# Order of the first transfers, a split preparation, and a third buffer of normed x tiles in a decoder layer

**Trace summary.** One profiled execution on the slowest core, in us unless ns is written; L12 is line 12 of the kernel. 1 busy time (PEld: TensorE's weight loads), 2 busy tenths in 40 slices (PEclk: granted clock), 3 DMA queues, 4 the chain that ended last, 5 costly groups with the idle time before them and its releaser, 6 DMA issues.

```text
span 1717.6 us, 29586 instructions; the slowest of 8 cores (1699.9 to 1717.6 us)
## 1 busy us (share of the span) xinstructions
PE 1572.3 (92%) x10436; PEld 919.1 (54%) x10436; DVE 655.0 (38%) x1108; ACT 530.6 (31%) x1061; POOL 220.8 (13%) x315
## 2 busy tenths in 40 slices
PE   2879899978988879999979999999999999999797
PEld 1445454545645456765435566666666666665343
DVE  2673533367554335555413342222222222222116
ACT  2544543464442234554313331111111111111005
POOL 1000000235335001111101000000000000001000
PEclk9999999999999999999989999999999999999999
DMA  9634232455967757887967425434434434437905
GB/s 234 203 88 65 34 50 37 86 106 114 172 124 160 154 132 119 155 144 143 170 126 118 79 44 119 74 58 72 74 59 71 74 60 71 74 60 151 236 1 221
DMA packets 93435, 186.08 MB, mean 108 GB/s; under 512 B 12240, under 2 KB 56400, under 8 KB 88400
## 3 DMA queue, kind: packets, MB, share of 16 engines
q0 software_dynamic: 39248, 116.41, 41.0%
q1 hardware_dynamic: 54048, 67.79, 12.8%
HBM read 274.67 MB, written 22.54 MB: 173 GB/s over the span
## 4 chain that ended last, share of the span: by engine, by line
PE 74%; DMA 9%; DVE 6%; ACT 5%; issue 4%; SPq 1%; DVEq 0%; POOL 0%; ACTq 0%; POOLq 0%
PE dps L617 70%; DMA xr<-x 3%; DMA wu<-wt 2%; DMA hgrn_s<-S0f 1%; DMA anat<-dcb 1%; DMA mv<-stg 1%; DMA S0f<-shgrn 1%; ACT xs L912 1%; DVE uph L1306 1%; DVE fb L1197 1%; DVE hT L1177 1%; DMA conv_p<-ufp_t 0%; PE aav L617 0%; PE asc L617 0%; ACT fs L929 0%
## 5 line engine op out<-in xcount | busy, mean ns | idle before, releaser
L617 PE MATMUL dps<-hT,wu 128*128 128x384 bf16 (+2 forms) x5376 | 938.9, 330 | 26.2 <-DVE ao L1358 11.0
L617 PEld LDWEIGHTS dps<-hT,wu 128*128 128x128 bf16 x5376 | 519.6, 99 | 384.7 <-issue 49.7
L1096 ACT ACTIVATE gt<-dps,cols 128x384 f32<-128x384 f32 x144 | 83.8, 582 | 464.3 <-PE dps L617 464.2
L1501 POOL DMA_DIRECT2D wu<-wt x132 | 71.4, 543 | 942.4 <-PE dps L617 893.3
L1431 DVE SCALAR_TENSOR_TENSOR tt<-gt,dps 128x384 f32<-128x384 f32 x96 | 53.3, 555 | 261.8 <-PE dps L617 261.8
L617 PE MATMUL dps<-wu,merged 128*128 128x512 bf16 x576 | 128.4, 385 | 11.2 <-DVE xr L1440 9.7
L617 PEld LDWEIGHTS dps<-wu,merged 128*128 128x128 bf16 x576 | 56.6, 99 | 82.9 <-issue 18.3
L1429 DVE SCALAR_TENSOR_TENSOR acc<-gt,dps 128x384 f32<-128x384 f32 x48 | 26.6, 555 | 145.7 <-PE dps L617 145.7
L617 PE MATMUL dps<-wu,hT 128*128 128x512 bf16 x288 | 66.8, 386 | 12.1 <-DMA wu<-wt 7.4
L617 PE MATMUL dps<-ob,wu 128*128 128x384 bf16 x384 | 70.3, 326 | 0.0
L617 PE MATMUL dps<-ao,wu 128*128 128x384 bf16 x384 | 70.3, 326 | 0.0
(11 more groups left out here) (196 smaller groups left out, 1572.5 us busy)
## 6 DMA issues: line engine op xcount, KB each, us to landing
wu<-wt POOLq DMA_DIRECT2D x132, 512.0 KB, 6.3
wu<-w_proj POOLq DMA_DIRECT2D x48, 256.0 KB, 5.8
xt<-x SPq DMA_DIRECT2D x9, 1024.0 KB, 12.5
xr<-x SPq DMA_DIRECT2D x9, 1024.0 KB, 24.4
y<-xr SPq DMA_DIRECT2D x9, 1024.0 KB, 3.9
xt<-xprev SPq DMA_DIRECT2D x8, 1024.0 KB, 6.1
S0f<-shgrn SPq DMA_DIRECT2D x32, 256.0 KB, 4.8
hgrn_s<-S0f SPq DMA_DIRECT2D x32, 256.0 KB, 4.4
```

The lines of the kernel that those rows point to most:

```text
L617: ins = e.matmul(out=out, lhsT=l, rhs=r, start=(i == 0), stop=(i == n - 1))
L1096: e.activation(out=gt[n % 2], in_=dps[bank_of[d_no[s]]][:, 0:384], func=AF.Tanh, scale=0.5, bias=cols[:, C_BGATE + i * 16 + f:C_BGATE + i ...
L1501: e.dma_start(out=view, in_=src).then_inc(sem, 16)
```

**Timings so far.**

| | before |
|---|---|
| median of three runs (lowest, highest) | 1720.45 us (1716.9, 1864.62) |
| profiled execution: time; span of its slowest core | 1719.16 us; 1717.6 us |
| spans of the eight cores | 1699.9 to 1717.6 us |
| TensorE matmul busy | 1572.3 us (92%) |
| VectorE, ScalarE, GpSimd busy | 655.0, 530.6, 220.8 us |
| share of the chain that ended last | TensorE 74%, DMA 9%, VectorE 6%, ScalarE 5% |

**Task.**

```python
h = rmsnorm(x, g_pre)
proj = h @ w_in            # 2048 -> c_val c_glu c_silu | hq hf hi hog | aq a_silu | gates
f = lb + (1 - lb) * sigmoid(hf)                    # branch B: gated recurrence
o, S_new = hgrn2_scan(hq, f, hi, S0)
pB = (rmsnorm(o) * silu(hog)) @ w_hgrn_out
pA = (silu(layernorm(dwconv(c_val * sigmoid(c_glu)))) * silu(c_silu)) @ w_conv_out
pC = (softmax_attention(aq, mk, mv) * silu(a_silu)) @ w_attn_out
y = rmsnorm(x + (gates(pA, pB, pC)) @ w_out, g_final)
```

**Change tried.** The steps NA run three tiles ahead of NT, with a third buffer xs, and within a round NT now comes ahead of NA. SyncE transfers the identity alone and the columns (gain, biases) behind the first x tile, the rest of the constants ahead of the seventh, and waits for the first two weight tiles before it issues the third x tile. GpSimd waits for the third x tile before it issues the fifth weight tile. The preparation of lbc and of the gate biases moves into a step I behind V(0, 4), and no engine but TensorE (for the identity) awaits a common end of the preparation.

```diff
-    put("NA", 0)
-    put("NA", 1)
+    for i in range(3):
+        put("NA", i)
     put("NT", 0)
     for j in range(9):
-        put("NA", j + 2)
         put("NT", j + 1)
+        put("NA", j + 3)
         put("V", 0, j)
+        if j == 4:
+            put("I")
     for j in range(6):
-        put("NA", j + 11)
         put("NT", j + 10)
+        if j < 5:
+            put("NA", j + 12)
...
-    xn = [... for i in range(2)]
+    xn = [Region(lo, lo + 4).at("xs%d" % i, (P, D), BF16) for i, lo in enumerate((181, 185, 202.5))]
...
# ScalarE, step NA
-                if i >= 2:
-                    e.wait_ge(nt_pe, i - 1)
+                if i >= 3:
+                    e.wait_ge(nt_pe, i - 2)
...
# ScalarE and VectorE: the lbc and gate bias operations move from ahead of all steps into step "I";
# VectorE there also waits for the rest of the constants and the two GpSimd memsets
-        await_all(e, END_INIT)
# VectorE, ahead of all steps
-        e.wait_ge(c_full, 32)
-        e.tensor_copy(out=ident_bf, in_=ident_f).then_inc(i_dve, 1)
...
+        e.wait_ge(ident_in, 16)
+        e.tensor_copy(out=ident_bf, in_=ident_f).then_inc(i_dve, 1)
# VectorE, step NT
+                if i == 0:
+                    e.wait_ge(cols_in, 16)
# GpSimd
-        for i in load_behind[-1]:
+        for n, i in enumerate(load_behind[-1]):
+            if n == 4:
+                e.wait_ge(x_in[2], 16)
             load(i)
+        e.wait_ge(c_in, 16)
# SyncE, loop over the 17 x tiles
             if i == 1:
-                e.dma_start(out=cols, in_=cols_d[:, :]).then_inc(c_full, 16)
-                e.dma_start(out=consts, in_=consts_d[:, :]).then_inc(c_full, 16)
+                e.dma_start(out=ident_f, in_=consts_d[:, K_IDENT:K_IDENT + P]).then_inc(ident_in, 16)
+                e.dma_start(out=cols, in_=cols_d[:, :]).then_inc(cols_in, 16)
+            if i == 6:
+                e.dma_start(out=consts[:, P:NCONST], in_=consts_d[:, P:NCONST]).then_inc(c_in, 16)
+            if i == 2:
+                for u in range(2):
+                    e.wait_ge(w_sem[u], 16)
```

More of the change, by code:

```diff
@@ L409, in build_program @@
     khp = [Region(181 + 2 * i, 183 + 2 * i).at("khp%d" % i, (P, 8, P), BF16) for i in range(4)]
-    xn = [Region(181 + 4 * i, 185 + 4 * i).at("xs%d" % i, (P, D), BF16) for i in range(2)]
+    xn = [Region(lo, lo + 4).at("xs%d" % i, (P, D), BF16) for i, lo in enumerate((181, 185, 202.5))]
     S0b = [Region(185 + i, 186 + i).at("S0b%d" % i, (P, 4, P), BF16) for i in range(2)]
@@ L533, in build_program @@
     gfin_in = S("gfin_in")
-    c_full, i_dve, i_act, i_pool = S("c_full"), S("i_dve"), S("i_act"), S("i_pool")
+    ident_in, cols_in, c_in, i_dve, i_act, i_pool = S("ident_in"), S("cols_in"), S("c_in"), S("i_dve"), S("i_act"), S("i_pool")
     MM = [0]
@@ L599, in c0n @@
         return 384 * b, (3 if b < 2 else 2)
-    END_INIT = [(i_dve, 9), (i_act, 3), (i_pool, 2), (c_full, 32)]
     SC = float(256) ** -0.5
@@ L644, in front @@
                 for k in range(KC):
-                    ins = e.transpose(out=tp[i % 2][:, k, :], in_=xn[i % 2][:, k * P:(k + 1) * P], identity=ident_bf)
+                    ins = e.transpose(out=tp[i % 2][:, k, :], in_=xn[i % 3][:, k * P:(k + 1) * P], identity=ident_bf)
                 ins.then_inc(nt_pe, 1)
@@ L890, in front @@
                 e.matmul(out=pss, lhsT=ones_bf, rhs=sq, start=True, stop=True).then_inc(R_pe, 1)
-        await_all(e, END_INIT)
+        e.wait_ge(i_dve, 6)
         for s in steps:
@@ L908, in front @@
                 e.wait_ge(x_in[i % 3], 16 * (i // 3 + 1))
-                if i >= 2:
-                    e.wait_ge(nt_pe, i - 1)
-                e.activation(out=xn[i % 2], in_=xt[i % 3], func=AF.Square, accum_out=g3[:, 0:1]).then_inc(n_act, 1)
+                if i >= 3:
+                    e.wait_ge(nt_pe, i - 2)
+                e.activation(out=xn[i % 3], in_=xt[i % 3], func=AF.Square, accum_out=g3[:, 0:1]).then_inc(n_act, 1)
                 e.wait_ge(n_act, 3 * i + 1)
@@ L916, in front @@
                 e.activation(out=g3[:, 2:3], in_=g3[:, 1:2], func=AF.Exp, scale=-0.5).then_inc(n_act, 1)
+            elif kind == "I":
+                e.wait_ge(i_dve, 7)
+                e.activation(out=lbc[:, 8:16], in_=lbc[:, 0:8], func=AF.Exp).then_inc(i_act, 1)
+                e.wait_ge(i_act, 1)
+                e.activation(out=lbc[:, 8:16], in_=lbc[:, 8:16], func=AF.Ln, bias=1.0).then_inc(i_act, 1)
+                e.wait_ge(i_act, 2)
+                e.activation(out=lbc[:, 8:16], in_=lbc[:, 8:16], func=AF.Exp, scale=-1.0).then_inc(i_act, 1)
+                e.wait_ge(i_dve, 9)
             elif kind == "V":
@@ L1154, in act_program @@
         nc.scalar.preload_act_table_set("natural_log_exp_and_others")
[L1155 to L1161, removed]
         for s in steps:
@@ L1170, in front @@
                 e.wait_ge(n_act, 3 * i + 3)
-                e.tensor_scalar(out=xn[i % 2], in0=xt[i % 3], scalar1=gstat[:, 3 * i + 2:3 * i + 3], scalar2=None, op0=ALU.mult).then_inc(nx_dve, 1)
+                e.tensor_scalar(out=xn[i % 3], in0=xt[i % 3], scalar1=gstat[:, 3 * i + 2:3 * i + 3], scalar2=None, op0=ALU.mult).then_inc(nx_dve, 1)
+            elif kind == "I":
+                e.tensor_tensor(out=lbc[:, 0:8], in0=cols[:, C_LB0:C_LB0 + 8], in1=cols[:, C_LB1:C_LB1 + 8], op=ALU.subtract).then_inc(i_dve, 1)
+                bg = cols[:, C_BGATE:C_BGATE + 48]
+                e.tensor_scalar(out=bg, in0=bg, scalar1=0.5, scalar2=None, op0=ALU.mult).then_inc(i_dve, 1)
+                e.wait_ge(i_act, 3)
+                e.tensor_scalar(out=lbc[:, 16:24], in0=lbc[:, 8:16], scalar1=-1.0, scalar2=None, op0=ALU.mult).then_inc(i_dve, 1)
+                e.wait_ge(c_in, 16)
+                e.wait_ge(i_pool, 2)
             elif kind == "NT":
@@ L1473, in front @@
                     e.tensor_tensor(out=out, in0=anat[:, c, :, m0:m0 + 64].rearrange("p r m -> p m r"), in1=out, op=ALU.mult).then_inc(am_dve, 1)
-        e.wait_ge(c_full, 32)
-        e.tensor_copy(out=ident_bf, in_=ident_f).then_inc(i_dve, 1)
         e.memset(ap=ones_bf, constant=1.0).then_inc(i_dve, 1)
-        e.tensor_tensor(out=lbc[:, 0:8], in0=cols[:, C_LB0:C_LB0 + 8], in1=cols[:, C_LB1:C_LB1 + 8], op=ALU.subtract).then_inc(i_dve, 1)
         e.memset(ap=mid, constant=0.0).then_inc(i_dve, 1)
```

**Outcome.** Change in run time: -0.7%.

The changed kernel took 1706.37 us, the median of ten runs (1704.14 to 1714.74), beside 1719.62 us for the kernel before run in turn with it. The ratio is 0.993, 95% interval 0.9912 to 0.9949, so about 12 us are gone. The profiled execution's slowest core, core 3 as before, took 1704.6 us instead of 1717.6, 13.0 us less. TensorE's busy time is the same 1572.3 us.

What follows compares the result with a forecast made beforehand. The prediction held that the change acts on about the first 120 us alone, bounded there by transfers and a chain of waits, not TensorE. Its terms, 10 + 5 - 2 = 13 us, gave 1706 us, range 1697 to 1717.

Steps and rivals of the forecast that it cites:

- this loop: Before the dense run: a chain of waits through ScalarE and VectorE turning once per two token tiles, 10.53 us.
- first projection at about 24 us, 10 us earlier: Start of kernel: four weight tiles compete with two x tiles and a small identity, some 4.3 MB; 10 us gained.
- about 0.6 us less for each of nine tiles, 5 us: Nine tiles after the first projection: norm three tiles ahead and gain multiplication before scaling break the loop; 5 us gained.
- part of the second gain is lost to waiting for x, say 2 us: After the loop breaks, transfers become the limit, about 22 MB in some 90 us; 2 us lost.
- the dense stages behind move up unchanged: Long dense run of matmuls carrying most of the span: moves up unchanged behind the 13 us gain.
- The sum of 13 us: Total gain before the dense run: 10 + 5 - 2 = 13 us, for a predicted 1706 us.

**Why the time was right and its parts were not.**

**The cause of the outcome.** The kernel became about 12 us faster (ratio 0.993) because of the order of the steps in the list, not because of the transfers. With the new list and the third buffer alone, and transfers and preparation as before, the kernel took 1708.02 us, ratio 0.9929 (0.9896 to 0.9962): the whole gain, as far as the interval tells. With the new transfers and preparation alone it took 1717.04 us, ratio 0.9974. In the kernel before, the copy of a projection stood ahead of the next norm on ScalarE, VectorE's scaling waited for that norm, the gain multiplication of another tile stood behind that scaling, and the projection after the next waited for it: 10.53 us per two tiles. In the changed kernel TensorE alone sets the pace, 4.35 us per tile, 0.89 for the transpositions and 3.45 for the projection.

The prediction named this loop and both ways in which the list changed, and it takes both. The gain multiplication ahead of the scaling, alone, gave 4.90 us per tile and ratio 0.9963; the norm a tile further ahead, alone, left 10.53 us per two tiles and ratio 1.0021, whose interval includes 1. With the first alone a tile's scaling still comes right before its own transposition and behind the gain multiplication of the tile before; the lead takes the scaling out of that loop. The third buffer itself isn't needed beside both: with two buffers and everything else of the change the ratio is 0.9925. (Order alone with two buffers and the old transfers was not run.)

The Trainium skill, page "TensorE: Matmul & The Clock Gate", section "Architectural detail: the array is 16× 32×32, not 1× 128×128", says that the queues of ScalarE and VectorE are strictly first in, first out. The traces agree: in the changed kernel the gain multiplication of tile 0 starts at 32.21 us, behind the scaling of tile 2 at 31.01 us, though its transposition had begun at 11.88 us.

**Step that failed: "first projection at about 24 us, 10 us earlier".** It started at 34.64 us, 0.1 us later than before. I counted bytes, and the bytes were nearly right: in the kernel with the new transfers and the old list, where the first gain multiplication stands ahead of the third scaling, the first projection started at 26.81 us, 7.75 us earlier than in the kernel before and released by a weight tile. What I overlooked was that the new list puts the scaling of the third tile ahead of the first gain multiplication, while the third tile's transfer is the one held back. The same order that broke the loop later closed a wait at the start. Moving the first transposition and gain multiplication ahead of the third norm brought the first projection to 27.38 us.

Even so the term would have been worth little: in that kernel the lead of 7.3 us shrank to 1.5 us at the last transposition, mainly because the norms then waited for x tiles (2.83 us for one at 49.59 us), and the ratio was 0.9926.

On the transfers, the Trainium skill, page "Trainium Kernel Development and Optimization", section "Key Constraints", says that transfers issued from the SP, ACT and POOL queues run on the same 16 DMA engines and interleave. The traces agree: in the changed kernel the engines' busy share was 1.02 from 20 to 40 us at 265 GB/s, and a weight tile that GpSimd issued at 4 us, while SyncE's x tiles were under way, took 23.6 us to land where the median of all 132 is 5.7 us.

**Term mis-sized: "about 0.6 us less for each of nine tiles, 5 us".** It measured 12.3 us at the last transposition. The nine V projections gave 6.9 us, because TensorE needs 4.35 us per tile and not the 4.5 or more that I allowed. The other 5.4 us came in the F and Q steps, where seven more tiles are normed, transposed and multiplied; I left these out, though they are in the same list and turned in the same order; TensorE's waits there fell from 11.1 to 5.0 us.

**Term that did not appear: "part of the second gain is lost to waiting for x, say 2 us", with the transfers as the limit.** TensorE was busy 47.00 of 47 us from 41 to 88 us, so x tiles cost nothing there and TensorE was the limit. x tiles did cost time where the first projection came earlier, at 27.38 us.

**Right: "the dense stages behind move up unchanged".** On the slowest core 12.3 us at the last transposition, 13.0 us at the end of the span. The other cores' spans scatter too much in single executions to show it so closely (from 21.7 us shorter to 3.2 longer), but the ratio of 0.993, about 12 us, agrees.

The sum of 13 us was right by luck: a term of 10 us that did not happen was nearly made up by a term of 5 us that was really 12 and a loss of 2 us that did not come. The mechanism of the second term was right; that of the first was not.

**What to carry to other kernels.**

When every engine walks one list of steps, write out each engine's own order and look for an operation that a later engine needs now standing behind one that waits for another engine: changing both the order within a round and the lead of the producer took the pace here from 5.26 to 4.35 us per tile, while either alone gave half or nothing. Check the same order for the first rounds too, where the transfer that one holds back on purpose may be the one that everything now waits behind. An earlier start is worth only what the next limit leaves of it: 7.3 us became 1.5.

**What the runs showed that I had not expected.**

TensorE's granted clock fell after short pauses. In the changed kernel it was 0.57 from 97 to 105 us, a mean between its levels of 1.2 and 2.4 GHz, after TensorE had been busy 5.10 of the 9 us before. In the kernel with the new transfers alone it was 0.59 from 63 to 70 us, after 2.35 busy of 5 us, and a projection took 6.33 us there instead of 3.61. The windows of that kernel:
```profile
58.00:63.00 5.00, 2.35 (x22) 1.25 (x20) 3.44 (x3) 4.05 (x9) 0.00 (x0) 0.89 0.17 43
63.00:70.00 7.00, 6.81 (x28) 2.90 (x29) 3.44 (x3) 0.39 (x1) 0.00 (x0) 0.59 0.77 272
```
So a wait of TensorE can cost more than its own length: that one projection took 2.7 us more. The change did not bring this in: in the kernel before the clock was 0.50 from 105 to 109 us, after a wait of 5.46 us.

The first projection is slow as well, 5.4 to 6.5 us on the slowest core of each kernel, though the records grant a clock of 1.00 there; why was not tried.
